# First loads on two queues, x split in quarters between bundles of scores, four scores kept back

## The chip, the cores and the metric

The kernel runs on one Trainium2 chip on 8 cores at once, with the same program on each. A core has TensorE (PE), VectorE (DVE), ScalarE (ACT), GpSimd (POOL) and SyncE (SP), which only issues transfers here. ScalarE issues transfers too, on a queue of its own. Each engine works through its own list in order and waits on semaphores. The metric is the device time of the slowest core in microseconds; lower is better.

## The reference

One layer of a hybrid streaming encoder on a prompt of 2048 tokens and 8 streams of 16 new tokens with 512 cached keys each. One projection of x (2064 tokens a core, 1024 features) feeds everything:

```
h = x @ w_in            # split: z_s, xbc, dt, q, k, v, z_a, qi, ki, wi
xbc = silu(causal_conv4(xbc));  dt = softplus(dt + bias);  y_ssd = chunked SSD scan (Mamba-2)
s = qi . ki  (8 indexer heads of 64)
score = sum_h wi_h * relu(s_h), masked by chunk;  pick the top 256 keys of each query (132 for new tokens)
att = softmax(q.k * scale - alibi) over the picked keys @ v, times silu(z_a)
y = LN(alpha * x + concat(y_ssd, att) @ w_out)
```

Each core has 256 prompt tokens of its own, its 16 new tokens, and, as the keys and the state need them, all 1792 tokens before its own.

## The kernel before

The change lies in the first of four stages, `stage_project`. It makes all projections that need every token, the indexer's scores, and the choice of keys, and it goes over to convolutions and the state.

Precision: a product of float32 values is made as three matmuls of "high" and "low" parts (`PARTS`). The high part of x or of a weight is a cast to F32R, the low part what is left of it. For x VectorE makes both (`x_part`, L1002 and L1006). For the early weights ScalarE casts (`high`, L737) and GpSimd subtracts (`low`, L963).

Groups: a group is one block of 128 weight columns (88 for `kdw`, which holds the indexer keys, dt and wi) against one cut of tokens: the own cut of 272 tokens, then 512, 512, 512 and 256 tokens before it. It has 24 matmuls: 8 slices of features times 3 products. They are numbered in order: 0 is kdw on the own tokens, 1 to 4 are the four query blocks `qi`, 5 is kdw on the first 512 tokens, 6 and 7 the block K 0 on the own and the first cut, 8 kdw on the second cut, 9 K 0, 10 kdw on the third, 11 K 0, 12 kdw on the fourth (256 tokens), 13 K 0, 14 to 18 block K 1, then V and others.

Scores: `units` holds the score work. The first 16 units are the new tokens against the cached keys (264 columns each), then 16 for each of the four cuts of keys (512 columns, 384 for half of those of the last cut), 80 in all. A unit is two matmuls on PE (L674), a relu on ScalarE (L889, two buffers) and a multiply and add into `S` on VectorE (L1081; the first head of each goes straight from PSUM, L1075). PE uses three PSUM banks for them in turn.

Order: every engine runs the same generator `schedule`. For each group PE makes the first half (`half`), then four scores, the second half (`group`), four scores. After a kdw group its keys are copied to all places and split (`keep_keys`: ScalarE L913, VectorE L1045), its 16 new units join the list `waiting`, and one group later the dt and wi columns are transposed (`rows`: PE L655, VectorE L1062). In `rows(0)` PE waits for `c_in` to reach 32, which two transfers of 16 each bring: `c_ident` (the identity matrix for the transposes) and `c_after` (a mask that is used much later, at L685):

```python
pe.wait_ge(evac, kdw_groups[k] + 1)
if k == 0:
    pe.wait_ge(c_in, 32)
wait(pe, dw_out, k)
```

The parts of x are split on VectorE ahead of groups 1, 4, 6 and 8 (`X_BEFORE`), each cut at once. VectorE also subtracts the low parts of the queries after groups 1 to 4 (L1015), and PE reuses the PSUM bank of group 1 for group 5 only after that.

Loads: SyncE issues own x and kdw in halves, then the query blocks with ident, `c_after` and the cached keys (`kc`) between them, the first cut of x after block 4, small constants, then all other weights, each when its slot is free. ScalarE issues the second, third and fourth cut of x after groups 0, 3 and 5, and the store of the new indexer keys `ki`. The weights of kdw land in rows of 88 columns inside slots of 128.

After the last unit VectorE runs `choose()`: the scores are padded (`pad`, a load issued by ScalarE with the last unit), turned into integer codes, and 33 rounds of bisection find the bar of each query, with ScalarE counting for one of the three score tiles. PE meanwhile goes on with groups 15 to about 60.

Of the kernel before, what the change touches and what calls it, by code (L numbers as in the profile page):

```python
# [22 lines left out]
P = 128  # L23
# [4 lines left out]
PAST = 512  # L28
OWN = SEQ // NCORES
OWNW = OWN + NT  # L30
# [188 lines left out]
NSW = 3  # L219
# [50 lines left out]
def stage_project(nc, b):  # L270

    with ExitStack() as ctx:
# [20 lines left out]


# [73 lines left out]
        x_own_in = [sem(f"x_own_in{i}") for i in range(2)]  # L368
# [3 lines left out]
        X_BY_POOL = ()  # L372
        X1_AFTER = 4
        X_AFTER = [0, 3, 5]
        X_BEFORE = {1: 1, 4: 2, 6: 3, 8: 4}
# [90 lines left out]
        def schedule(x_part, half, group, keep_keys, rows, unit, first_conv, high, silu_of, turn, state):  # L466
# [80 lines left out]
        with nc.Block() as block:  # L547
            @block.sync
            def _(sp):
                def load_w(blk, halves=(0, 1)):  # L550
# [4 lines left out]
                    for kh in halves:  # L555
                        kk = slice(4 * kh, 4 * kh + 4)
                        if kind == "kdw":
                            src, dst = ins["w_kdw"][:, kk, :], weight(2, slot)[:, kk, 0:NR]
                        else:
                            src, dst = ins["w_cols"][w_index(kind, i), :, kk, :], weight(2, slot)[:, kk, :]  # L560
                        sp.dma_start(dst, src).then_inc(w_in[slot][kh], 16)
                for kh in range(2):
                    kk = slice(4 * kh, 4 * kh + 4)
                    sp.dma_start(xo_raw[:, kk, :], ins["x_T"][:, kk, XO:TOK]).then_inc(x_own_in[kh], 16)
                    load_w(0, (kh,))
                for blk in range(1, NSW + NSX):
                    load_w(blk)
                    if blk == 1:
                        sp.dma_start(b.ident[:, :], ins["c_ident"]).then_inc(c_in, 16)
                        sp.dma_start(b.after[:, :], ins["c_after"]).then_inc(c_in, 16)  # L570
# [2018 lines left out]
```

## Time and profile before

| what | value |
|---|---|
| median of 3 runs | 860.99 us (859.43 to 862.7) |
| the profiled execution | 857.4 us, its span on the slowest core 855.6 us |
| spans of the 8 cores | 847.8 to 855.6 us |
| PE busy | 758.3 us (89% of the span) |
| VectorE busy | 611.9 us (72%) |
| ScalarE busy | 359.2 us (42%) |
| GpSimd busy | 220.9 us (26%) |
| HBM read, written | 59.54 MB, 14.54 MB |

The profile is of one execution, on its slowest core. Busy is the time in which an engine executed at least one instruction; it says nothing of whether the next instruction was late. The span runs from the first instruction to the last; the time of the execution is 1.8 us longer.

### The profile page before, as it was taken

The page shows a single profiled execution, that of the slowest core. Times are in us where ns is not written, and L with a number is a line of the kernel's source. Part 1 is how long each engine was busy: PE and PEld are TensorE (multiplying, and loading weights), DVE is VectorE, ACT ScalarE, POOL GpSimd, SP SyncE. Part 2 cuts the span into 40 slices and gives each one's busy share as a digit, 9 for nine tenths or more (in the row PEclk, how much of TensorE's full clock was granted, in tenths as well). Part 3 has the DMA queues.
Part 4 walks back from the last instruction along what each step waited for, and adds up shares of the span by engine and source line. Part 5 has one row for each costly group of instructions (what it writes and reads, how often), then busy time and mean ns, then how long its engine had stood idle before and what let it go on. Part 6 is the DMA issues. An engine that isn't in the chain of part 4 may idle for free. (4 is left out here: it accounts for less than half of the span.)

```text
span 855.6 us, 12025 instructions; the slowest of 8 cores (847.8 to 855.6 us)
## 1 busy us (share of the span) xinstructions
PE 758.3 (89%) x4652; PEld 661.7 (77%) x4652; DVE 611.9 (72%) x1010; ACT 359.2 (42%) x639; POOL 220.9 (26%) x145
## 2 busy tenths in 40 slices
PE   4657998999997999498899999789997999999993
PEld 4535677899897898487788988788796778777992
DVE  2666767799999999979987855435564777666454
ACT  3323454166445632433333222254343855566332
POOL 4330004010334059401011000076565900004002
PEclk9877999999999999889999999999999999999997
DMA  8830001211323045301111100176246000021721
GB/s 215 236 129 15 12 13 63 93 58 50 113 87 125 32 136 170 121 26 56 35 48 51 44 7 25 30 243 221 80 141 223 25 1 14 13 88 32 270 107 53
DMA packets 38393, 74.86 MB, mean 88 GB/s; under 512 B 6080, under 2 KB 16992, under 8 KB 36544
## 3 DMA queue, kind: packets, MB, share of 16 engines
q1 hardware_dynamic: 22928, 51.20, 18.8%
q10 hardware_dynamic: 15408, 22.89, 8.1%
q8 instruction: 37, 0.61, 0.3%
q14 instruction: 20, 0.16, 0.1%
HBM read 59.54 MB, written 14.54 MB: 87 GB/s over the span
## 5 line engine op out<-in xcount | busy, mean ns | idle before, releaser
L642 PE MATMUL PS<-x_xh,w_wh 128*128 128x512 f32 (+3 forms) x416 | 158.2, 380 | 15.8 <-DVE index_qs L1015 7.7
L642 PE MATMUL PS<-x_xh,w_wl 128*128 128x512 f32 (+3 forms) x416 | 154.9, 372 | 0.0
L642 PE MATMUL PS<-x_xl,w_wh 128*128 128x512 f32 (+3 forms) x416 | 154.7, 372 | 0.0
L963 POOL TENSOR_TENSOR w_wl<-w_raw_w_raw,w_wh 128x512 fp32r<-128x512 f32 (+1 forms) x54 | 82.6, 1537 | 133.5 <-ACT w_wh L737 131.3
L642 PEld LDWEIGHTS PS<-x_xh,w_wh 128*128 128x128 f32 (+1 forms) x416 | 80.2, 193 | 29.7 <-issue 12.5
L1095 DVE TENSOR_SCALAR_CACHE_REDUCE spare_spare<-index_S,all_few 128x2048 bf16<-128x2048 f32 (+1 forms) x66 | 99.3, 1542 | 0.0
L642 PEld LDWEIGHTS PS<-x_xl,w_wh 128*128 128x128 f32 (+1 forms) x416 | 79.8, 192 | 14.7 <-issue 1.0
L642 PEld LDWEIGHTS PS<-x_xh,w_wl 128*128 128x128 f32 (+1 forms) x416 | 80.1, 193 | 13.5 <-issue 0.8
L896 ACT ACTIVATE PS<-index_S,all_few 128x1920 f32<-128x1920 f32 (+1 forms) x33 | 61.6, 1867 | 57.9 <-DVE all_few L1104 41.7
L961 POOL CAST w_wh<-w_raw_w_raw 128x512 fp32r<-128x512 f32 x28 | 27.8, 994 | 217.1 <-DMA w_raw_w_raw<-in_w_cols 217.1
L1036 DVE SCALAR_TENSOR_TENSOR state_acc<-raw_raw,all_par,state_acc 128x512 f32<-128x512 f32 (+2 forms) x117 | 79.3, 678 | 4.2
L1765 POOL TENSOR_TENSOR w_wl<-w_raw_w_raw,w_wh 128x512 fp32r<-128x512 f32 x32 | 45.3, 1437 | 116.2 <-ACT w_wh L1657 116.2
L642 PE MATMUL PS<-own_xo_h,w_wh 128*128 128x272 f32 (+2 forms) x200 | 59.8, 299 | 12.3 <-POOL w_wl L963 12.3
L1081 DVE SCALAR_TENSOR_TENSOR index_S<-index_relu,all_wi,index_S 128x512 f32<-128x512 f32 (+2 forms) x70 | 46.8, 707 | 25.2 <-ACT index_relu L889 24.0
L2264 DVE TENSOR_TENSOR low_slots_ptl<-PS,top_slots_pth 128x512 fp32r<-128x512 f32 x62 | 41.7, 687 | 30.7 <-ACT top_slots_pth L2190 30.5
L642 PE MATMUL PS<-own_xo_h,w_wl 128*128 128x272 f32 (+2 forms) x200 | 58.9, 295 | 0.0
L642 PE MATMUL PS<-own_xo_l,w_wh 128*128 128x272 f32 (+2 forms) x200 | 58.8, 294 | 0.0
L889 ACT ACTIVATE index_relu<-PS 128x512 f32<-128x512 f32 (+2 forms) x70 | 36.6, 544 | 52.3 <-PE PS L674 36.6
L2190 ACT CAST top_slots_pth<-PS 128x512 fp32r<-128x512 f32 x62 | 35.3, 585 | 39.0 <-PE PS L2134 37.0
L642 PEld LDWEIGHTS PS<-own_xo_h,w_wh 128*128 128x128 f32 (+1 forms) x200 | 38.4, 192 | 13.3 <-POOL w_wl L963 12.7
L1033 DVE TENSOR_SCALAR state_acc<-raw_raw,all_par 128x512 f32<-128x512 f32 (+2 forms) x39 | 19.1, 490 | 31.1 <-ACT raw_raw L877 25.3
L1483 PE MATMUL PS<-own_xo_h,w_wh 128*128 128x272 f32 x128 | 40.4, 316 | 0.5 <-POOL w_wl L1765 0.5
(361 smaller groups left out, 1901.2 us busy)
## 6 DMA issues: line engine op xcount, KB each, us to landing
w_raw_w_raw<-in_w_cols SPq DMA_DIRECT2D x52, 256.0 KB, 3.7
w_raw_w_raw<-in_w_cols SPq DMA_DIRECT2D x16, 512.0 KB, 3.6
out_raw_raw<-in_w_out SPq DMA_DIRECT2D x8, 1024.0 KB, 6.0
x_raw_x_raw<-in_x_T ACTq DMA_DIRECT2D x2, 2048.0 KB, 14.6
raw_sp<-staged_st ACTq DMA_DIRECT2D x12, 256.0 KB, 2.2
raw_raw<-raw_sp ACTq DMA_DIRECT2D x8, 257.5 KB, 2.9
x_raw_x_raw<-in_x_T SPq DMA_DIRECT2D x1, 2048.0 KB, 17.4
v_sp<-staged_st ACTq DMA_DIRECT2D x8, 256.0 KB, 2.1
```

The costliest lines, as they stand in the source:

```text
L642: last = mm(PS[0:cols, i % 4, 0:w], weight(a, slot)[:, kt, 0:cols], x_of_tokens(x, kt, c0, w), start=(kt == 0 and n == 0), stop=(kt == KT ...
L889: ac(relu[0:SROWS[j], k % 2, 0:w], PS[0:SROWS[j], (4, 5, 7)[n % 3], 0:w], ACT.Relu).then_inc(relu_done, 1)
L896: ac(PS[:, 4:8, :].rearrange("p a c -> p (a c)")[:, 0:SEL[0][1]], codes, ACT.Sign, scale=-1.0, bias=cand[:, 0:1], accum_out=count[:, 0:1]) ...
L961: gp.tensor_copy(high_part, raw_part).then_inc(w_hi_by_pool, 1)
L963: gp.tensor_tensor(weight(1, slot)[:, kk, 0:cols], raw_part, high_part, ALU.subtract).then_inc(w_lo, 1)
L1036: v.scalar_tensor_tensor(dst, src[:, j:j + W], wgt[j], dst, ALU.mult, ALU.add).then_inc(conv, 1)
L1081: ins_ = v.scalar_tensor_tensor(to, src, by, to, ALU.mult, ALU.add)
L1095: v.tensor_scalar(spare[0:SROWS[j], j - 1, 0:SEL[j][1]], code_view(j, n), cand[0:SROWS[j], j:j + 1], None, ALU.is_ge, ALU.add, accum_out=c ...
L1483: last = mm(to, (wh, wl)[a][:, k % NSW, kt, :], (xo_h, xo_l)[q][:, kt, PRE - XO:], start=(kt == 0 and n == 0), stop=(kt == KT - 1 and n == 2))
L1765: gp.tensor_tensor(wl[:, s, kk, :], w_raw[:, s, kk, :], wh[:, s, kk, :], ALU.subtract).then_inc(w_lo, 1)
L2190: nc.scalar.copy(pt[0][:, s].rearrange("p h c -> p (h c)"), PS[:, PT_BANK[c % 3], :]).then_inc(pt_hi, 1)
L2264: v.tensor_tensor(pt[1][:, s].rearrange("p h c -> p (h c)"), PS[:, PT_BANK[c % 3], :], pt[0][:, s].rearrange("p h c -> p (h c)"), ALU.subt ...
```

## The change

Five things, all in `stage_project`:

1. The first loads go on two queues. SyncE issues own x in quarters (two slices of features each), the query blocks 2 and 4, ident, the cached keys, quarters 0 and 2 of the first cut of x, and only then `c_after`. ScalarE issues kdw and block 1 ahead of its first cast, block 3 ahead of the cast of block 1, and quarters 1 and 3 of the first cut ahead of the cast of block 2. kdw's parts are packed to 88 columns in SBUF (`weight_of`).
2. SyncE then waits for group 0's copy, stores `ki`, and issues the other loads in the order: block 5, second cut of x, small constants, block 6, third and fourth cut, the rest. ScalarE issues no more x.
3. x is split on VectorE in quarters (`x_piece`), placed by `X_PIECES`: key (i, 0) is ahead of group i, (i, 1) ahead of the first bundle of scores in group i, (i, 2) ahead of the second. PE waits for a quarter every two slices of features.
4. The split of the cached keys has its own place, after group 2 (`cached`); block 5 is cast after group 4.
5. `n_scores`: the second kdw group has no scores in its first place and four in its second; up to the last kdw group four a place, after it six. So four older units are left when a new set of keys comes.

```diff
+        ACT_LOADS, ACT_X = {0: (0, 1), 1: (3,)}, (1, 3)
+        X_PIECES = {(3, 0): [(1, 0), (1, 1)], (4, 0): [(1, 2)], (5, 0): [(1, 3)],
+                    (6, 1): [(2, 0)], (7, 1): [(2, 1)], (7, 2): [(2, 2)], (8, 1): [(2, 3)],
+                    (8, 2): [(3, 0)], (9, 1): [(3, 1)], (9, 2): [(3, 2)], (10, 1): [(3, 3)],
+                    (10, 2): [(4, 0), (4, 1)], (11, 1): [(4, 2)], (11, 2): [(4, 3)]}
+        CACHED_AFTER = 2
...
+        def n_scores(i, second):
+            if i == kdw_groups[1]:
+                return 4 if second else 0
+            return 6 if i > kdw_groups[-1] else 4
...
-                    highs.setdefault(landed_by(blk), []).append(blk)
+                    highs.setdefault(max(landed_by(blk), qi_groups[-1]), []).append(blk)
             waiting = []
-            x_part(0)
+            x_own()
             for i in ORDER:
-                if i in X_BEFORE:
-                    x_part(X_BEFORE[i])
+                for piece in X_PIECES.get((i, 0), ()):
+                    x_piece(*piece)
...
                 if waiting and i > qi_groups[-1]:
                     half(i)
-                    scores(waiting[:4])
-                    waiting = waiting[4:]
+                    for piece in X_PIECES.get((i, 1), ()):
+                        x_piece(*piece)
+                    scores(waiting[:n_scores(i, False)])
+                    waiting = waiting[n_scores(i, False):]
                 group(i)
+                if i == CACHED_AFTER:
+                    cached()
                 for blk in highs.get(i, ()):
                     high(blk)
+                for piece in X_PIECES.get((i, 2), ()):
+                    x_piece(*piece)
                 if i > qi_groups[-1]:
-                    scores(waiting[:4])
-                    waiting = waiting[4:]
+                    scores(waiting[:n_scores(i, True)])
+                    waiting = waiting[n_scores(i, True):]
...
+                for q in range(NPIECE):
+                    kk = slice(2 * q, 2 * q + 2)
+                    sp.dma_start(xo_raw[:, kk, :], ins["x_T"][:, kk, XO:TOK]).then_inc(x_own_in[q], 16)
+                load_w(2)
+                sp.dma_start(b.ident[:, :], ins["c_ident"]).then_inc(c_in, 16)
+                load_w(4)
+                sp.dma_start(kc, ins["kidx_T"]).then_inc(kc_in, 16)
+                c0, w = CUTS[1]
+                for q in range(NPIECE):
+                    if q not in ACT_X:
+                        kk = slice(2 * q, 2 * q + 2)
+                        sp.dma_start(x_raw[:, kk, c0:c0 + w], ins["x_T"][:, kk, c0:c0 + w]).then_inc(x_first_in[q], 16)
+                sp.dma_start(b.after[:, :], ins["c_after"]).then_inc(c_in, 16)
+                sp.wait_ge(evac, 1)
+                sp.dma_start(b.outs["ki"], kdw[0:ID, 0:OWNW]).then_inc(ki_st, 16)
+                load_w(NSW + NSX)
+                load_x(2)
...
+                load_w(NSW + NSX + 1)
+                load_x(3)
+                load_x(4)
...
+                        if kt % 2 == 0 and i in kdw_groups:
+                            pe.wait_ge(x_lo[kdw_groups.index(i)], kt // 2 + 1)
...
+                def cached():
+                    act.wait_ge(kc_in, 16)
...
                 def high(blk):
                     slot = SLOTS[blk][0]
-                    cols = NR if BLOCKS[blk][0] == "kdw" else P
+                    for early in ACT_LOADS.get(blk, ()):
+                        load_first(early)
+                    if blk == 2:
+                        c0, w = CUTS[1]
+                        for q in ACT_X:
...
-                    if i in X_AFTER:
-                        load_x(2 + X_AFTER.index(i))
...
-                    if n == 0:
-                        act.dma_start(b.outs["ki"], kdw[0:ID, 0:w]).then_inc(ki_st, 16)
...
+                def x_piece(k, q):
                     c0, w = CUTS[k]
+                    kk = slice(2 * q, 2 * q + 2)
+                    dve.wait_ge(x_first_in[q] if k == 1 else x_in[k], 16)
+                    v.tensor_copy(xh[:, kk, c0:c0 + w], x_raw[:, kk, c0:c0 + w]).then_inc(x_hi, 1)
+                    dve.wait_ge(x_hi, NPIECE * k + q + 1)
+                    v.tensor_tensor(xl[:, kk, c0:c0 + w], x_raw[:, kk, c0:c0 + w], xh[:, kk, c0:c0 + w],
                                     ALU.subtract).then_inc(x_lo[k], 1)
```

## Rows read from the trace of the kernel before

**Rows 1.** The page: span, busy shares, and the granted clock in 40 slices

```profile
span 855.6 us, 12025 instructions; the slowest of 8 cores (847.8 to 855.6 us)
...
PE 758.3 (89%) x4652; PEld 661.7 (77%) x4652; DVE 611.9 (72%) x1010; ACT 359.2 (42%) x639; POOL 220.9 (26%) x145
...
PEclk9877999999999999889999999999999999999997
```

**Rows 2.** Windows: stretch, length, busy us per engine, granted clock, DMA share, GB/s

```profile
0.00:10.07 10.07, 0.00 (x0) 0.00 (x0) 2.63 (x10) 1.77 (x2) 1.27 (x5) 1.00 0.72 170
10.07:30.88 20.81, 18.76 (x123) 17.93 (x123) 4.57 (x9) 9.54 (x20) 11.57 (x9) 1.00 0.95 264
38.52:42.97 4.45, 4.44 (x12) 2.59 (x12) 4.15 (x9) 2.14 (x5) 4.10 (x4) 0.64 0.56 122
60.00:70.00 10.00, 3.20 (x23) 2.20 (x22) 9.50 (x8) 1.94 (x6) 0.00 (x0) 0.78 0.18 61
70.00:80.00 10.00, 9.73 (x36) 7.31 (x34) 5.15 (x13) 2.63 (x7) 0.00 (x0) 0.71 0.01 2
```

**Rows 3.** PE's waits, 0 to 160 us: total us, times, longest

```profile
PE PS L642 <- POOL w_wl L963: 11.5, 2, 10.1
PE PS L674 <- ACT index_relu L889: 8.2, 5, 6.5
PE PS L642 <- DVE index_qs L1015: 7.7, 1, 7.7
PE PS L674 <- DVE index_qs L1015: 6.8, 1, 6.8
PE PS L674 <- DVE index_ks_c L1045: 3.4, 1, 3.4
PE PS L674 <- DVE index_ks_a L1045: 1.3, 1, 1.3
```

**Rows 4.** Timeline of VectorE: start, us, operation, count, idle before

```profile
30.73 2.29 DVE L1002 CAST x_xh<-x_raw_x_raw 128x4096 fp32r<-128x4096 f32 x1 [3.08 <-DMA x_raw_x_raw<-in_x_T]
...
33.05 4.43 DVE L1006 TENSOR_TENSOR x_xl<-x_raw_x_raw,x_xh 128x4096 fp32r<-128x4096 f32 x1
...
37.51 0.91 DVE L1015 TENSOR_TENSOR index_qs<-PS,index_qs 64x272 fp32r<-64x272 f32 x2
...
43.36 5.37 DVE L1006 TENSOR_TENSOR x_xl<-x_raw_x_raw,x_xh 128x4096 fp32r<-128x4096 f32 x1
...
68.41 1.87 DVE L1081 SCALAR_TENSOR_TENSOR index_S<-index_relu,all_wi,index_S 16x264 f32<-16x264 f32 x4
...
72.53 0.43 DVE L1062 COPY all_dw<-PS 128x24 f32<-128x24 f32 x4
...
89.29 2.88 DVE L1081 SCALAR_TENSOR_TENSOR index_S<-index_relu,all_wi,index_S 128x512 f32<-128x512 f32 x4
...
95.67 1.38 DVE L1045 TENSOR_TENSOR index_b_ks_b<-index_kdw,index_b_ks_b 64x512 fp32r<-64x512 f32 x2 [0.38 <-ACT index_b_ks_b L913]
```

**Rows 5.** Timeline of PE: half groups (L642) and bundles of scores (L674)

```profile
104.24 0.45 PE L642 MATMUL PS<-x_xh,w_wh 128*88 128x512 f32 x1
...
107.02 2.04 PE L674 MATMUL PS<-index_b_ks_b,index_qs 128*128 128x512 f32 x8
...
108.89 0.40 PE L642 MATMUL PS<-x_xh,w_wh 128*88 128x512 f32 x1
...
150.21 1.97 PE L674 MATMUL PS<-index_ks_c,index_qs 128*128 128x384 f32 x8
```

**Rows 6.** Timeline of ScalarE: last query weight cast, and the padding load

```profile
20.20 0.62 ACT L737 CAST extra_wh_x<-w_raw_x_w_raw_x 128x512 fp32r<-128x512 f32 x1 [0.17 <-DMA w_raw_x_w_raw_x<-in_w_cols]
...
152.79 0.34 ACTq L888 DMA_DIRECT2D pad_pad<-in_c_pad  x1
```

**Rows 7.** Timeline of VectorE: start of the selection and first convolution

```profile
157.99 2.16 DVE L1113 TENSOR_TENSOR index_S<-index_S,pad_pad 128x1920 f32<-128x1920 f32 x1 [3.08 <-DMA pad_pad<-in_c_pad]
...
344.74 0.42 DVE L1033 TENSOR_SCALAR state_acc<-raw_raw,all_par 128x275 f32<-128x275 f32 x1
```

More of the change, by code:

```diff
@@ L367, in stage_project @@
         CUTS = [OWN_CUT] + PRE_CUTS
-        x_own_in = [sem(f"x_own_in{i}") for i in range(2)]
+        NPIECE = KT // 2
+        x_own_in = [sem(f"x_own_in{i}") for i in range(NPIECE)]
+        x_first_in = [sem(f"x_first_in{i}") for i in range(NPIECE)]
         x_in = [sem(f"x_in{i}") for i in range(len(CUTS))]
@@ L464, in landed_by, with schedule @@
             return ORDER[at]
-        def schedule(x_part, half, group, keep_keys, rows, unit, first_conv, high, silu_of, turn, state):
+        def n_scores(i, second):
+            if i == kdw_groups[1]:
+                return 4 if second else 0
+            return 6 if i > kdw_groups[-1] else 4
+        def schedule(x_own, x_piece, cached, half, group, keep_keys, rows, unit, first_conv, high, silu_of, turn, state):
             def scores(us):
@@ L556, in load_w @@
                         kk = slice(4 * kh, 4 * kh + 4)
[L557 to L570, printed above, removed]
-                        sp.dma_start(kc, ins["kidx_T"]).then_inc(kc_in, 16)
-                    if blk == X1_AFTER:
-                        c0, w = CUTS[1]
-                        sp.dma_start(x_raw[:, :, c0:c0 + w], ins["x_T"][:, :, c0:c0 + w]).then_inc(x_in[1], 16)
+                        sp.dma_start(weight(2, slot)[:, kk, :], ins["w_cols"][w_index(kind, i), :, kk, :]
+                                     ).then_inc(w_in[slot][kh], 16)
@@ L641, in part_of_group @@
                         for n, (a, x) in enumerate(PARTS):
[L642 removed]
+                            last = mm(PS[0:cols, i % 4, 0:w], weight_of(blk, a)[:, kt, 0:cols],
                                       x_of_tokens(x, kt, c0, w), start=(kt == 0 and n == 0),
@@ L712, in state @@
                     last.then_inc(stated, 1)
-                schedule(nothing, half, group, nothing, rows, unit, first_conv, nothing, nothing, turn, state)
+                schedule(nothing, nothing, nothing, half, group, nothing, rows, unit, first_conv, nothing, nothing, turn, state)
             @block.scalar
@@ L938, in silu_of @@
                     ac(silu_target(i), acc(n)[:, 0:out_width(i)], ACT.Silu).then_inc(silu, 1)
-                schedule(x_part, nothing, group, keep_keys, nothing, unit, first_conv, high, silu_of, nothing, nothing)
+                schedule(nothing, nothing, cached, nothing, group, keep_keys, nothing, unit, first_conv, high, silu_of, nothing, nothing)
                 act.wait_ge(stated, len(x_of))
@@ L1050, in keep_keys, with cached @@
                     last.then_inc(k_lo, 1)
-                    if n == 0:
-                        dve.wait_ge(kc_hi, 1)
-                        for q in range(2):
-                            last = v.tensor_tensor(kis[q * ID:(q + 1) * ID, 1, 0:PAST], kc, kis[0:ID, 0, 0:PAST],
-                                                   ALU.subtract)
-                        last.then_inc(kc_lo, 1)
+                def cached():
+                    dve.wait_ge(kc_hi, 1)
+                    for q in range(2):
+                        last = v.tensor_tensor(kis[q * ID:(q + 1) * ID, 1, 0:PAST], kc, kis[0:ID, 0, 0:PAST],
+                                               ALU.subtract)
+                    last.then_inc(kc_lo, 1)
                 def rows(k):
@@ L1248, in turn @@
                                         ALU.mult).then_inc(xw_ready, 1)
-                schedule(x_part, nothing, group, keep_keys, rows, unit, decays, nothing, nothing, turn, nothing)
+                schedule(x_own, x_piece, cached, nothing, group, keep_keys, rows, unit, decays, nothing, nothing, turn, nothing)
 def pieces(n, w):
```

88 lines of the change are left out of this document (35 added, 53 removed).

## The prediction

> **What bounds the kernel now.** I read the views in this order. The page [rows 1] has TensorE (PE) busy 89% of the span, and its granted clock at 0.8 and 0.7 in the second to fourth slices of 21.4 us: the trouble is at the start. The windows [rows 2] place it: no matmul before 10.07 us, 3.20 of 10 us busy from 60 to 70. The list of PE's waits up to 160 us [rows 3] says who ended them: the split weights of GpSimd (11.5 us), the low parts of the indexer queries from VectorE (7.7 and 6.8), a relu (6.5 of 8.2 in one piece), and new keys three times (1.3, 1.3, 3.4). VectorE's rows [rows 4] show what stood in its way when the queries waited: x_part(1) from 30.73 us (2.29 + 4.43) before the first query subtraction at 37.51, x_part(2) with a subtraction of 5.37 from 43.36 before the last ones; x_part(3) came before the accumulations of scores at 68.41. PE takes its work in order, so all of it is lost.
>
> The last bundle of scores starts on PE at 150.21 us [rows 5]; ScalarE issues the load of the padding row with the last unit at 152.79 [rows 6]. From there another engine sets the pace: choose() begins when all 80 units are summed and that row has come, at 157.99, and the first convolution stands at 344.74 [rows 7], while PE has groups to fill the time. So **the number that counts is when the last score unit is done**, now 152.8 us. What comes later hangs on it, or on PE's groups, and should move as a block.
>
> **First loads.** The bytes stay: own x 1.13 MB, kdw weights 0.36, four query blocks 2.10, constants 0.26, x of the first 512 tokens 2.10. [Rows 2] give 170 GB/s up to 10.07 us and 264 up to 30.88. kdw is now first on ScalarE's queue beside own x on SyncE's, in rows of 1,408 B and not 352 in SBUF; PE may start between 7 and 10.07 us, I take 8. The fourth quarter of own x shares with 0.88 MB on the other queue: 2.0 MB at 170 GB/s are 12 us, 1 us for VectorE's pair, 1.4 for the matmuls: kdw's group ends near 15, the first query group near 18.5. Where in those bounds it falls changes nothing that follows, for this reason:
>
> **One wait is moved without being touched.** rows(0), PE's transposes after the first query group (L652), waits for c_in to reach 32, for ident and c_after both. Before, c_after was issued ahead of x. Now SyncE issues it behind its two quarters of x. Ahead of it on that queue are 1.13 + 1.05 + 0.07 + 0.13 + 1.05 = 3.4 MB, and ScalarE's queue has 2.46 MB at the same time. If they share equally it lands when all 5.95 MB have moved: 10.07 + (5.95 - 1.71)/0.264 = 26.1 us; with a microsecond of lag **27** (bounds: 22 if ScalarE's quarters go out late, 29). Behind rows(0) on PE are query groups 2 to 4; behind rows_turned on VectorE are the query subtractions and all quarters of x. So PE idles some 8 us. After the 7.65 us of before, its first half group took 4.45 us at a granted 0.64 [rows 2], against 2.78 us warm (104.24 to 107.02, [rows 5]): the lower level of 1.2 GHz, 1.7 us lost. Three query groups at 2 x 2.78 x 272/512 = 3.0 us and this loss end at 37.9, against 30.88 now.
>
> The Trainium skill ("DMA: Bandwidth & Descriptors", Issuing engines are not separate DMA queues) says that DMAs of all issuing engines run on the same 16 engines and interleave, so that a second issuer saves only issue time. By that rule the two queues bring x no sooner; the trace moved 264 GB/s with mostly one queue in use, and a sum of bytes over that rate comes to the same 26 us.
>
> **x in quarters.** A quarter is (2.29 + 4.43)/4 plus some 0.15 us for the extra pair, 1.85 us. VectorE after 27: rows 0.5, then query group 2 (PE 31.8, 0.9 for ScalarE's copies, 0.9 to subtract [rows 4]) to 33.6, the cached keys 1.4 (moved, the same work, as wide as [rows 4]'s keys), quarters 0 and 1 to 38.7, subtraction 39.6, quarter 2 41.5, subtraction 42.4, quarter 3 **44.3**. PE follows and ends kdw's second group 1.4 us later, at 45.7. In the old order PE's start of it was 38.5 and its second half had to wait for x_part(2) and 6.8 us of queries.
>
> **From there to the last score.** VectorE's price of a bundle of four units is 1.9 us at 264 columns and 2.9 at 512, keys 1.4, rows 0.45 [rows 4]; PE's is 2.8 for a half group and 1.9 for four scores [rows 5]. VectorE's column per group, PE's in brackets:
> i=5: four units end 48.3, ScalarE casts the keys, keys done 50.9.
> i=6: 1.85+2x1.9+0.45 = 6.1 (5.2). i=7: 2x1.85+1.9+2.9 = 8.5 (8.6). i=8: 2x1.85+2x2.9+1.4 = 10.9 (9.4). i=9: 2x1.85+2x2.9+0.45 = 9.95 (9.4). i=10: 1.85+2x0.95+2x2.9+1.4 = 10.95 (9.4). i=11: 2x0.95+5.8+0.45 = 8.15 (9.4, but PE is a bundle ahead by then). i=12: 5.8+1.4 = 7.2 (6.7). i=13: ten units, 2.9+6x0.7+0.45 + 1 for new keys = 8.6 (8.3). i=14: PE's again, two halves and eight units of 0.42: 9.0.
> 50.9 + 6.1+8.6+10.9+9.95+10.95+8.15+7.2+8.6+9.0 = 130.4; some 1.5 us more where ScalarE's casts stand between accumulations and keys: the last unit at **132 us**.
>
> What costs nothing in that list, with its cover: the four kept-back units (1.9 us on PE) stand where 1.3, 1.3 and 3.4 us were idle; without them those 6 us return. Keeping four back is made up by six a slot after the last kdw group, so the last unit stays in i=14. The second cut of x is held until kdw's group is out, near 23 us, lands when 8.6 MB have moved, near 37, and is read at 51; the third waits for the third group (32) and is read after 70. The store of ki leaves ScalarE, which then has nothing due. PE's column alone would give about 82 from 45.7, VectorE's 80: neither is free.
>
> **Sum.** 152.8 - 132 = 20.8 us. The profiled execution took 857.4 us (span 855.6); 857.4 - 20.8 = 836.6. The median shown is 3.6 us above it, so **840 us**.
>
> **Rivals.**
> *c_after is early.* If SyncE's queue passes ScalarE's, c_after lands near 21, and rows(0) waits only for ScalarE's copy behind its last query cast (20.20 + 0.62 + 0.4 us, [rows 6]). The same list then ends kdw's second group near 39: 7 us more, 833. For: no row shows two loaded queues sharing. Against: nothing favours one queue. Chance 0.15.
> *The relay of relus is the pace.* There are two relu buffers: accumulation k frees one, and ScalarE needs perhaps 0.8 us with its signals for relu k+2 while VectorE does k+1 in 0.72. Each of the 64 wide units may cost 0.1 more, 6.4 us, and VectorE runs longer beside GpSimd (5.37 against 4.43 for the same subtraction [rows 4]), 2 to 4 us. 840 + 9 = 849, at most 852. Against: the four at 89.29 took 2.88 in one piece. Chance 0.19.
> *TensorE stays at its lower level* (the other side). From 70 to 80 us the granted clock was 0.71 though PE was 97% busy [rows 2]. If a PE fed by VectorE in bits stays there, a half group costs 4.5 to 5.1 us and not 2.8: 20 halves by 2.2 and 64 wide units by 0.3 are 63 us more. It decides once a third of the stretch is low (21 us); two thirds give 840 + 42 = 882. Against: from the fifth slice on, with waits of 1.3 us in it, the page has 9s [rows 1]. Chance 0.06.
> The Trainium skill ("TensorE: Matmul & The Clock Gate", HAM oscillation) holds that a PE made to wait at every tile falls back each time. The trace shows that for 7.65 us and not for 1.3; by that rule this rival needs long waits.
> *Nothing is left of it.* Something in the selection or the convolutions that does not move takes the gain: 861. I find none; 0.05.
>
> **Numbers.** Forecast 0.55, rivals 0.15, 0.19, 0.06, 0.05. 0.5% is 4.3 us, about what can be told from no change. Faster: 0.55 + 0.15 + 0.18 = 0.88; same 0.05 + 0.01; slower 0.06. c_after's bounds (22 and 29) give 835 to 842 for the forecast; the relay reaches 852 and the early case 831: the range is 831 to 852.
>
> **What will show it.** Right: PE idle some 8 us before L652's transposes at 27, ended by c_after's landing; kdw's second group ending near 46; VectorE near full from 45 to 115 us; no wait for new keys over 1 us; the padding load at 132; 187 us from its landing to the first convolution, as before. Wrong: a granted clock under 0.9 between 50 and 130 us, four accumulations over 3.2 us, or a first convolution less than 15 us earlier than 344.7.

## The result, and the profile after

The changed kernel takes 852.1 us (median of 5 runs, 847.54 us the fastest) where the kernel before took 862.1 beside it. The ratio is 0.9867, 95% interval 0.9835 to 0.9898, which is 11.5 us of 862.1; it leaves out the executions in which the cores of a die ran at a lower granted clock than the others, and of the profiles of runs 2 and 5 below, which are of that kind, only the first 145 us are used. The forecast was 840 in a range of 831 to 852, so the median lies at the range's upper edge. The direction was right, and the last score unit did set what followed; the gain is a little over half of the 20.8 us that the sum gave. The profiled execution took 847.54 us, and its page answers to [rows 1]:

```profile
span 845.7 us, 12059 instructions; the slowest of 8 cores (834.8 to 845.7 us)
...
PE 755.5 (89%) x4652; PEld 658.8 (78%) x4652; DVE 620.8 (73%) x1038; ACT 358.9 (42%) x639; POOL 213.7 (25%) x145
...
PEclk9999999999999999799999999999899999999997
```

The 28 more instructions of VectorE are the quarters. The low slices at the start (8, 7 and 7 before) are gone. The slowest core is now another one (core 5); the core read before is core 3, so all that follows compares core 3 with core 3, or the mean of all eight with the mean of all eight. Here are eight points of the argument on core 3, in us from its first instruction. The first column answers to [rows 4, 6, 7].

```
                                          before  forecast  after
PE, rows(0): transposes start             21.35   27        26.41
VectorE, keys of cut 1: subtraction       60.32   49.5      51.32
VectorE, keys of cut 2                    95.67   75.1      77.84
VectorE, keys of cut 3                   116.28   96.0     102.66
VectorE, keys of cut 4                   134.06  111.35    120.99
ScalarE, padding load (last unit)        152.79  132       142.20
VectorE, first convolution               344.74  324       332.58
span of core 3                           855.6   834.8     844.2
```

(The forecast of the key subtractions is the prediction's own sum at the start of each; 324 and 834.8 are before less 20.8.) Over the eight cores the padding load comes 10.5 us earlier, the first convolution 11.0, the matmul behind it that reads `c_after` 9.9, and the span is 11.2 shorter. What was won by the last score unit was handed on as a block, as the prediction had it. So the missing 10 us of core 3 must lie in the first 142 us, and the table says where: 1.8 us by cut 1, 0.9 more to cut 2, 3.9 to cut 3, 3.0 to cut 4, 0.6 to the end, 10.2 in all.

PE's waits of core 3, 0 to 160 us, as [rows 3] (total us, times, longest):

```profile
PE PS L668 <- DVE own_xo_l L1018: 12.2, 4, 7.8
PE PS L668 <- DVE x_xl L1027: 3.9, 2, 2.7
PE PS L700 <- DVE index_S L1097: 3.7, 2, 2.6
PE PS L681 <- DMA all_after<-in_c_after: 3.4, 1, 3.4
PE PS L700 <- ACT index_relu L923: 3.2, 4, 1.5
PE PS L700 <- DVE index_ks_c L1066: 2.4, 1, 2.4
```

The waits for queries (7.7 and 6.8) and the long relu wait (6.5) are gone, and of the three waits for new keys only the last is left. Two are new: c_after, which was foreseen, and `index_S` L1097, which was not. That one is the product of VectorE that reads a score straight from PSUM, done for the first head of each new set of keys. The windows of the same core (length, busy us of PE, PEld, VectorE, ScalarE, GpSimd, granted clock, DMA share, GB/s), as [rows 2]:

```profile
0.00:10.07 10.07, 1.82 (x7) 1.46 (x8) 2.95 (x12) 2.78 (x4) 2.06 (x6) 1.00 0.76 184
10.07:30.88 20.81, 13.41 (x79) 12.48 (x80) 6.82 (x15) 7.23 (x18) 10.12 (x8) 1.00 0.94 257
60.00:70.00 10.00, 10.00 (x48) 7.22 (x46) 8.97 (x14) 3.94 (x9) 0.00 (x0) 1.00 0.09 30
70.00:80.00 10.00, 10.00 (x45) 7.55 (x45) 9.38 (x14) 6.52 (x12) 0.00 (x0) 1.00 0.00 0
80.00:90.00 10.00, 7.45 (x29) 5.41 (x28) 9.28 (x16) 2.88 (x5) 0.00 (x0) 0.81 0.07 26
90.00:100.00 10.00, 10.00 (x39) 6.90 (x38) 6.83 (x11) 3.85 (x7) 0.00 (x0) 0.85 0.01 2
120.00:130.00 10.00, 6.86 (x25) 5.47 (x24) 7.50 (x10) 2.78 (x6) 2.85 (x3) 0.68 0.05 7
```

From 60 to 80 us PE is full at a granted clock of 1.00, where it was 32% busy at 0.78 and then at 0.71. But there are new low stretches at 80 to 100 and at 120 to 130. PE's timeline (start, us, operation, idle before) shows how the first of them begins:

```profile
82.49 1.54 PE L700 MATMUL PS<-index_b_ks_b,index_qs 128*128 128x512 f32 x6
86.59 1.22 PE L700 MATMUL PS<-index_b_ks_b,index_qs 128*128 128x512 f32 x2 [2.55 <-DVE index_S L1097]
87.61 0.79 PE L681 MATMUL PS<-all_ident,index_kdw 88*128 88x88 f32 x4
88.11 0.71 PE L668 MATMUL PS<-x_xh,w_wh 128*88 128x512 f32 x1
88.62 0.63 PE L668 MATMUL PS<-x_xh,w_wl 128*88 128x512 f32 x1
89.05 0.63 PE L668 MATMUL PS<-x_xl,w_wh 128*88 128x512 f32 x1
```

After three scores of the new keys PE stands for 2.55 us, and the twelve matmuls of the next half group start 0.43 us apart, 512 columns at 1.2 GHz, and not 0.23 as those before: 2.4 us more. VectorE's timeline says what PE waited for, and what VectorE lost in turn:

```profile
81.12 2.89 DVE L1103 SCALAR_TENSOR_TENSOR index_S<-index_relu,all_wi,index_S 128x512 f32<-128x512 f32 x4
83.93 0.69 DVE L1025 CAST x_xh<-x_raw_x_raw 128x1024 fp32r<-128x1024 f32 x1
84.65 1.23 DVE L1027 TENSOR_TENSOR x_xl<-x_raw_x_raw,x_xh 128x1024 fp32r<-128x1024 f32 x1
85.79 1.40 DVE L1097 TENSOR_SCALAR index_S<-PS,all_wi 128x512 f32<-128x512 f32 x2
87.11 0.74 DVE L1103 SCALAR_TENSOR_TENSOR index_S<-index_relu,all_wi,index_S 128x512 f32<-128x512 f32 x1
88.48 0.75 DVE L1103 SCALAR_TENSOR_TENSOR index_S<-index_relu,all_wi,index_S 128x512 f32<-128x512 f32 x1 [0.62 <-ACT index_relu L923]
...
94.45 2.90 DVE L1103 SCALAR_TENSOR_TENSOR index_S<-index_relu,all_wi,index_S 128x512 f32<-128x512 f32 x4 [3.01 <-ACT index_relu L923]
```

The quarter of x at place (9, 2), cut 3's quarter 2 (83.93 to 85.8), stands ahead of the two products at 85.79. There are three PSUM buffers for scores; until the first product is out PE can write no fourth score. Later VectorE waits 0.62 and 3.01 us for scores that the slow PE had not made. All eight cores stood 2.5 to 2.6 us at this place, but core 5 did not fall to the lower level behind it: its matmuls of 512 columns come 0.23 us apart.

```profile
85.20 0.73 PE L700 MATMUL PS<-index_b_ks_b,index_qs 128*128 128x512 f32 x2 [2.50 <-DVE index_S L1097]
...
86.32 0.40 PE L668 MATMUL PS<-x_xh,w_wl 128*88 128x512 f32 x1
86.55 0.40 PE L668 MATMUL PS<-x_xl,w_wh 128*88 128x512 f32 x1
```

### The profile page after: what moved, and what is told of

Same layout as the page of the kernel before. It is cut to its first block and busy times, and to the rows that moved or that the text cites. A ratio compares the mean times of both kernels' runs of the same rounds, so it can differ in the third digit from the quotient of the medians.

```text
span 845.7 us, 12059 instructions; the slowest of 8 cores (834.8 to 845.7 us)
## 1 busy us (share of the span) xinstructions
PE 755.5 (89%) x4652; PEld 658.8 (78%) x4652; DVE 620.8 (73%) x1038; ACT 358.9 (42%) x639; POOL 213.7 (25%) x145
## 3 DMA queue, kind: packets, MB, share of 16 engines
q1 hardware_dynamic: 24032, 54.06, 20.3%
## 5 line engine op out<-in xcount | busy, mean ns | idle before, releaser
L668 PE MATMUL PS<-x_xh,w_wh 128*128 128x512 f32 (+3 forms) x416 | 156.2, 375 | 14.2 <-ACT staged_st L882 5.4
L668 PE MATMUL PS<-x_xh,w_wl 128*128 128x512 f32 (+3 forms) x416 | 152.8, 367 | 0.0
L994 POOL TENSOR_TENSOR w_wl<-w_raw_w_raw,w_wh 128x512 fp32r<-128x512 f32 (+1 forms) x54 | 79.0, 1471 | 134.1 <-ACT w_wh L773 131.8
L668 PEld LDWEIGHTS PS<-x_xh,w_wh 128*128 128x128 f32 (+1 forms) x416 | 78.7, 189 | 28.7 <-issue 7.1
L992 POOL CAST w_wh<-w_raw_w_raw 128x512 fp32r<-128x512 f32 x28 | 24.2, 864 | 212.2 <-DMA w_raw_w_raw<-in_w_cols 212.2
L668 PE MATMUL PS<-own_xo_h,w_wh 128*128 128x272 f32 (+2 forms) x200 | 61.6, 308 | 14.1 <-DVE own_xo_l L1018 10.3
L1103 DVE SCALAR_TENSOR_TENSOR index_S<-index_relu,all_wi,index_S 128x512 f32<-128x512 f32 (+2 forms) x70 | 48.7, 732 | 8.6 <-ACT index_relu L923 7.2
```

Of the source, the lines that this page charges most:

```text
L668: last = mm(PS[0:cols, i % 4, 0:w], weight_of(blk, a)[:, kt, 0:cols], x_of_tokens(x, kt, c0, w), start=(kt == 0 and n == 0), stop=(kt == K ...
L994: gp.tensor_tensor(weight_of(blk, 1)[:, kk, :], raw_part, high_part, ALU.subtract).then_inc(w_lo, 1)
L1103: ins_ = v.scalar_tensor_tensor(to, src, by, to, ALU.mult, ALU.add)
```

## The experiments

The means quoted are over the eight cores of a run's profile: "rows(0)" is the start of its transposes on PE, "last unit" the padding load. For the kernel before they are 20.7 and 151.2, after the change 25.8 and 140.7. Run 12 is the changed kernel once more: 26.5 and 140.3, which shows how far two runs of one kernel differ. Ratios are against the kernel before, with their 95% interval.

**1. c_after early.** The load goes out right behind ident.

```diff
                 sp.dma_start(b.ident[:, :], ins["c_ident"]).then_inc(c_in, 16)
+                sp.dma_start(b.after[:, :], ins["c_after"]).then_inc(c_in, 16)
...
-                sp.dma_start(b.after[:, :], ins["c_after"]).then_inc(c_in, 16)
                 sp.wait_ge(evac, 1)
```

> The changed kernel with one line moved: c_after is issued right behind ident, ahead of x. Theory A (the moved wait costs what it lasts): rows(0) on PE then waits for no transfer, the 3.4 to 5 us of idle before L681 go, the second kdw group and the last score unit come 3 to 4 us earlier, ratio to the kernel before 0.983. Theory B (c_after was the reason why the forecast of 20.8 us came out as about 11): the last unit comes 7 us or more earlier, ratio 0.978. Theory C (the order of the quarters on VectorE paces the stretch anyway): the start moves and the last unit does not, ratio 0.987 as with the change.

Measured: rows(0) at 23.1, last unit at 135.4 (5.3 us earlier), ratio 0.9853 [0.9818, 0.9889] where the change has 0.9867. That lies between the theories (3 to 4 us, and 7 or more). The wait is real and costs more at the last unit than the 3.4 us that PE stood on core 3. It is not the whole delay of rows(0), which is still 2.4 us later than in the kernel before. In the ratio only 1 to 2 us arrive, within its interval.

**2. No scores kept back.** `n_scores` returns 4 always, the rest of the change stands.

```diff
-            if i == kdw_groups[1]:
-                return 4 if second else 0
-            return 6 if i > kdw_groups[-1] else 4
+            return 4
```

> The changed kernel with n_scores always 4 (no units kept back for new keys, four before the second half of kdw's second group). Theory A (keeping back is worth the waits it covers): PE waits again 1.3, 1.3 and 3.4 us for new keys, and the last unit comes 4 to 6 us later, ratio 0.993. Theory B (PE waits for VectorE in other places in any case, so that keeping back only moves the wait): the last unit comes within 1.5 us of the changed kernel's, ratio 0.987 to 0.989.

Measured: last unit 143.7 (3.0 us later than in the changed kernel), ratio 0.9922 [0.9896, 0.9948]. The waits for new keys are back (1.6, 1.3 and 3.4 us on core 3). The six microseconds that the prediction laid to the four units are three, less than the 4 to 6 expected here and more than the 1.5 of the other theory.

**3. The loads only.** Old places and whole cuts of x, four scores a slot: only loads, cached keys and query casts are as changed.

```diff
-        X_PIECES = {(3, 0): [(1, 0), (1, 1)], (4, 0): [(1, 2)], ...
+        X_PIECES = {(k, 0): [(n, q) for q in range(NPIECE)] for k, n in ((1, 1), (4, 2), (6, 3), (8, 4))}
# and n_scores returns 4 always, as in run 2
```

> Only the loads of the change: x is split whole cut by whole cut ahead of groups 1, 4, 6 and 8 as before, and four scores a place. Theory A (the gain comes from the placing of x and scores on VectorE): the query subtractions again stand behind the first cut, PE idles 6 to 8 us twice, the last unit comes within 3 us of the kernel before, ratio 0.997 to 1.00. Theory B (two queues bring x so much sooner that the loads are most of the gain): ratio 0.990 or less.

Measured: last unit 154.2, 3.0 us later than before; ratio 1.0046 [1.0021, 1.0071]. So the new loads, with c_after's wait in them, are a small loss by themselves, and the whole gain, 13.5 us at the last unit, is in the places of x on VectorE and the units kept back (3.0 us of it by run 2). PE's waits on core 3 are the old ones again, with c_after's on top:

```profile
PE PS L695 <- DVE index_qs L1031: 9.0, 1, 9.0
PE PS L695 <- ACT index_relu L918: 8.6, 5, 7.6
PE PS L676 <- DMA all_after<-in_c_after: 4.1, 1, 4.1
PE PS L695 <- DVE index_ks_c L1061: 3.4, 1, 3.4
```

**4. The quarter behind the bundle.** The quarters at the places (7, 2), (9, 2) and (11, 2) go behind the second bundle of scores of their group, and no longer ahead of it.

```diff
-                    (6, 1): [(2, 0)], (7, 1): [(2, 1)], (7, 2): [(2, 2)], (8, 1): [(2, 3)],
+                    (6, 1): [(2, 0)], (7, 1): [(2, 1)], (7, 3): [(2, 2)], (8, 1): [(2, 3)],
# and (9, 2) -> (9, 3), (11, 2) -> (11, 3); a place (i, 3) behind scores()
```

> The changed kernel with three quarters of x moved from ahead of the bundle with the first heads of new keys to behind it, in groups 7, 9 and 11. VectorE does the same work. Theory A (PE loses time because it waits 2.6 us for VectorE's first products of new keys, L1097, and then runs at a lower granted clock, 0.83 to 0.91 on seven of eight cores from 80 to 100 us): the waits on L1097 are under 1 us in sum, the granted clock is 1.00 there, the last unit comes 4 to 6 us earlier, ratio 0.982. Theory B (the sum of VectorE's work is the pace and the clock of PE hardly matters): the last unit comes less than 1.5 us earlier, ratio 0.986 to 0.988.

**5. The wait filled.** Nothing is moved. PE runs 20 more matmuls of 128 columns, whose result nobody reads, ahead of the wait for VectorE's first product in group 9.

```diff
                 def unit(n, j, c0, w, h):
+                    if n >= 3 and unit_list[n - 3][3] == 0 and n - 3 == 32:
+                        for _ in range(20):
+                            mm(PS[:, 6, 384:512], qs[:, 0, 0:P], keys(c0, w)[:, 0, 0:P], start=True, stop=True)
                     if n >= 3 and unit_list[n - 3][3] == 0:
```

> The changed kernel and 20 matmuls of 128 columns whose result nobody reads, ahead of the one wait of the third new set of keys for VectorE (unit 35, where PE idles 2.5 us). They add work and change no order. Theory A (the idle stretch costs mostly by the lower clock behind it): the granted clock from 80 to 100 us is 1.00 on all cores instead of 0.89 in the mean, and the padding load comes 1.5 to 2.5 us earlier than 140.7 (mean over the cores). Theory B (PE at either clock waits for VectorE anyway): it comes within 0.7 us of 140.7 or later. Ratio in both cases 0.984 to 0.988, too close to tell.

Measured, 4 and 5 together, for they part the wait from the clock. In run 4 the last unit is at 139.3 and the ratio 0.9877 [0.9843, 0.9911]; in run 5 it is at 139.6 and 0.9885 [0.985, 0.9921]. From the keys of cut 2 to those of cut 3 they take 21.3 and 21.9 us where the changed kernel takes 23.8 (means). The window 80 to 90 us of core 3, in run 4:

```profile
80.00:90.00 10.00, 9.08 (x40) 6.24 (x39) 9.72 (x17) 3.13 (x6) 0.00 (x0) 1.00 0.07 26
```

and in run 5:

```profile
80.00:90.00 10.00, 9.67 (x55) 7.89 (x54) 9.73 (x17) 2.97 (x6) 0.00 (x0) 1.00 0.08 28
```

Run 5 is the telling one. It gives PE more to do and changes nothing in any order, and still it is 1.9 us faster in that stretch, with a granted clock of 1.00 from 80 to 100 us on all eight cores: the lower level after the wait was a cost of its own. At the last unit 1.1 us is left, 0.7 against run 12, which is near what two runs of one kernel differ by; 1.5 to 2.5 had been expected. Run 4 takes nearly all of the wait away too and gains hardly more, 1.4 us where 4 to 6 had been expected, because with the quarter of place (7, 2) behind its bundle the stretch from cut 1 to cut 2 became 1.6 us longer (28.1 against 26.5). Neither can be told from the changed kernel in the time of the run.

**7. c_after early, and only the two later quarters behind.** Run 1's edit; the quarters of places (9, 2) and (11, 2) behind their bundles as in run 4, that of (7, 2) left where the change has it. (There is no run 6.)

> Both mends that helped, in their best form: c_after right behind ident, and the quarters of x of groups 9 and 11 behind the bundle with the first heads (the one of group 7 stays ahead, since moving it made the stretch from the first to the second new keys 1.6 us longer). If the two add up (5.3 and about 3 us at the last unit): padding load at 132.5 in the mean over the cores, ratio 0.977 to 0.981. If PE and VectorE are by then equally full and one gain eats the other: 134.5 to 135.5, ratio 0.984.

Measured: last unit 132.6, ratio 0.9776 [0.9748, 0.9804], 842.3 us. The two gains add up as expected: 2.8 us more than run 1 has. Core 3 in the window that was at 0.81:

```profile
80.00:90.00 10.00, 10.00 (x47) 7.16 (x46) 9.69 (x18) 4.45 (x8) 0.00 (x0) 1.00 0.01 2
```

**8. One queue.** All the first loads on SyncE's queue, in the order of their use; ScalarE issues none.

```diff
-        ACT_LOADS, ACT_X = {0: (0, 1), 1: (3,)}, (1, 3)
+        ACT_LOADS, ACT_X = {}, ()
# SyncE: own x q0, q1, kdw half 0, q2, q3, kdw half 1, query block 1, ident, c_after,
#        cached keys, query blocks 2 to 4, the four quarters of x
```

> The changed kernel with all first loads on SyncE's queue, in the order of the kernel before (own x and kdw in turn, block 1, ident, c_after, cached keys, blocks 2 to 4, the quarters of x), all else as changed. To be held against the run with c_after early (padding load 135.4, ratio 0.985). Theory A (both issuers feed the same engines, a second queue brings nothing): padding load 134.5 to 136.5, ratio 0.984 to 0.987. Theory B (the second queue brings the first weights and x sooner): 138 or later, ratio 0.989 or more.

Measured: rows(0) at 20.3, last unit 133.8, ratio 0.9769 [0.9744, 0.9794], against 23.1, 135.4 and 0.9853 of run 1, which has the same c_after but two queues. The intervals don't touch: the loads on two queues cost something here, where one theory had no difference and the other a gain. Queue and order change together in this run, as own x and kdw now come in turn; run 11 below takes x alone.

**9. Quarters or whole cuts.** x of the first 512 tokens in quarters as changed; the three later cuts each in one piece of four quarters at (7, 1), (9, 1), (11, 1), between the same bundles.

> The changed kernel with cuts 2 to 4 of x split whole, four quarters in a row, ahead of the first bundle of groups 7, 9 and 11; the first cut stays in its quarters between the queries. The work of VectorE is the same. Theory A (a block of 7.5 us on VectorE starves PE of relus, which quarters avoid): PE waits 3 to 5 us at each of the two 512 cuts, the padding load comes 4 to 7 us later than 140.7, ratio 0.992 to 0.995. Theory B (what helped was only getting the first cut and the queries out of each other's way): within 1.5 us of 140.7, ratio 0.987 to 0.989.

Measured: last unit 150.9, ratio 0.9992 [0.9972, 1.0013]: all of the gain is gone. One row of PE's waits on core 3 has it:

```profile
PE PS L698 <- ACT index_relu L921: 11.5, 5, 5.1
```

A whole cut keeps VectorE from the accumulations for 7.5 us (56.16 to 63.7 on core 3), the two relu buffers stay full, and PE stops behind them. Spreading the work is worth 10.2 us, where 4 to 7 had been expected; moving it between the bundles is worth nothing without that. The granted clock from 50 to 80 us falls too, to 0.89 to 0.99 by core from 0.98 to 1.00; how the 10.2 us divide between wait and clock is not shown.

**10. One queue, and the quarters behind.** Run 8's loads with run 7's quarters.

> First loads on SyncE's queue alone, and the quarters of x of groups 9 and 11 behind the bundle with the first heads. If the two gains add (133.8 at the padding load with one queue, 2.8 us less for the quarters behind): 131 in the mean over the cores, ratio 0.973 to 0.976. If the quarters behind only help a late start: 133 or more, ratio 0.977.

**11. x on one queue.** Run 1, with the four quarters of x all on SyncE's queue and the early weights on both.

> The run with c_after early (two queues, padding load 135.4), but all four quarters of the first cut of x on SyncE's queue; the early weights stay split over both. Theory A (ScalarE's two quarters of x overtake the last query block, which SyncE's queue still holds, so that ScalarE's copy of group 0 and rows(0) come late): rows(0) at 21 us or earlier instead of 23.1, padding load at 133.5 to 134.5. Theory B (it is the early weights on ScalarE's queue that slow own x down): rows(0) stays at 22.5 or later, padding load 135 or later.

**12. The changed kernel again**, beside the last three.

> The changed kernel itself, beside the two others on one chip. Padding load at 140 to 141.5 in the mean over the cores, rows(0) at 25.5 to 26.5, ratio 0.985 to 0.989.

Measured: run 10 has the last unit at 132.1 and 0.9771 [0.9731, 0.9811], 840.5 us; run 11 has rows(0) at 22.2, the last unit at 134.0 and 0.9816 [0.9782, 0.9851]; run 12 repeats the change with 140.3 and 0.988 [0.9846, 0.9914]. Run 10 missed its expectation: what runs 7 and 8 gain does not add up, and 7, 8 and 10 are one result, 2.2 to 2.3% faster than the kernel before and about 1% faster than the changed one. Run 11 lies between 1 and 8. Its last unit came as theory A had it (133.5 to 134.5), its rows(0) as neither had (21 or earlier, 22.5 or later). One cause is in ScalarE's timeline, its copy of the first kdw group, which rows(0) reads. In run 1, on core 3:

```profile
22.73 0.62 ACT L773 CAST extra_wh_x<-w_raw_x_w_raw_x 128x512 fp32r<-128x512 f32 x1 [0.72 <-DMA w_raw_x_w_raw_x<-in_w_cols]
23.26 0.37 ACT L871 COPY index_kdw<-PS 88x272 f32<-88x272 f32 x1
```

in run 11:

```profile
19.92 0.37 ACT L871 COPY index_kdw<-PS 88x272 f32<-88x272 f32 x1
```

and in run 8:

```profile
19.45 0.38 ACT L876 COPY index_kdw<-PS 88x272 f32<-88x272 f32 x1
```

ScalarE works in order, and the copy stands behind the cast of the last query block. With x on both queues, ScalarE's quarters of x share the bandwidth with the last query block, which is still waiting on SyncE's queue, and that block is cast and the copy made later, though x itself isn't read before 33 us in the changed kernel. Core 3 shows this larger than it is. Over the eight cores the last query block lands at 22.0, 20.5 and 19.0 us in runs 1, 11 and 8, and the copy starts at 22.7, 21.2 and 19.6, so that x makes 1.5 us of it and not 3.3. PE's own first query group, which rows(0) follows too, ends at 22.6, 22.3 and 19.5. In run 11 that group ends after the copy has begun, and rows(0) wins only 0.9 us over run 1. The rest comes from own x: its last quarter lands at 14.9 and 15.0 us in runs 1 and 11 and at 11.0 in run 8, and VectorE's four splits of it on core 3 start, first and last, in run 1:

```profile
L1018 DVE TENSOR_TENSOR own_xo_l<-xo_raw_xo_raw,own_xo_h x4: 732/734/734, 7.7 to 16.4; 128x552 fp32r<-128x552 f32 x4
```

and in run 8:

```profile
L1023 DVE TENSOR_TENSOR own_xo_l<-xo_raw_xo_raw,own_xo_h x4: 732/733/734, 4.6 to 10.8; 128x552 fp32r<-128x552 f32 x4
```

Runs 11 and 8 themselves can't be told apart: their intervals overlap, and the last unit stands at 134.0 and 133.8.

## Why the prediction was right or wrong, point by point

**What bounds it, and the block.** Right. The last score unit set what followed: 10.5 us there, 11.0 at the first convolution, 11.2 of span. On cores 4, 5 and 7 VectorE waited 5.5, 5.7 and 3.2 us at 339 to 343 for a copy of ScalarE (`raw_raw` L836) ahead of a convolution (before, 1.4 and 2.2 on two cores); the mean span shows no loss by it.

**First loads.** PE starts at 7.79 us (8 taken). But it then waited three times more for quarters of own x, and its first query group ended at 23.0, not 18.5. The sum of bytes over the rate was right for the whole and wrong for the quarters: the fourth landed at 15.9 us on core 3 (12 taken), as it shared with the other queue's blocks for longer than the 2.0 MB counted. "Where in those bounds it falls changes nothing" held only while c_after was late; without that wait the loads decide when rows(0) starts (runs 11 and 8).

**c_after.** Right in place and nearly in size: it went out at 13.3 us, took 13.0 to land, and rows(0) began at 26.41 (27 forecast, 24.3 to 27.0 by core). That PE would stand 8 us was wrong, for it came to the wait later: it stood 3.4. The rival "c_after is early" did not come true on any core; run 1 makes it by hand and finds it worth 5.3 us at the last unit (7 forecast).

**Keys of cut 1, 1.8 us late.** The lower level after the wait was charged to the first matmuls behind rows(0). It came there on cores 1, 4, 6 and 7, where the matmuls of 272 columns behind rows(0) stood 0.23 us apart, but not on core 3. There it came one group further on: PE, which then followed VectorE's quarters, stood 2.72 us for the third of them and ran its last half group of kdw at 1.2 GHz.

```profile
41.61 0.56 PE L668 MATMUL PS<-x_xh,w_wh 128*88 128x512 f32 x1 [2.72 <-DVE x_xl L1027]
41.96 0.63 PE L668 MATMUL PS<-x_xh,w_wl 128*88 128x512 f32 x1
42.39 0.63 PE L668 MATMUL PS<-x_xl,w_wh 128*88 128x512 f32 x1
```

That quarter took 3.24 us where the two before had taken 1.92 and the forecast 1.85, with GpSimd busy beside it:

```profile
35.99 1.23 DVE L1027 TENSOR_TENSOR x_xl<-x_raw_x_raw,x_xh 128x1024 fp32r<-128x1024 f32 x1
...
38.19 1.08 DVE L1025 CAST x_xh<-x_raw_x_raw 128x1024 fp32r<-128x1024 f32 x1
39.30 2.16 DVE L1027 TENSOR_TENSOR x_xl<-x_raw_x_raw,x_xh 128x1024 fp32r<-128x1024 f32 x1
```

**The columns per group: the step that failed.** The prices in them were right: a quarter 0.69 + 1.23, four units 2.89, keys 1.38. The sum took for each group but one the longer of VectorE's column and PE's, as if the two ran side by side and PE stayed at its upper level. They wait for each other inside a group, and such a wait can cost more than it lasts. In groups 9 and 10 (3.9 us of the 10.2) the quarter stood ahead of the two products that PE needs first: VectorE then idled 0.62 and 3.01 us and 0.38 for the keys' cast, 4.0 in all. In groups 11 and 12 (3.0 us on core 3, 2.0 in the mean) it idled 1.06 and 0.42, and four accumulations beside GpSimd took 4.37 and not 2.89:

```profile
113.38 2.90 DVE L1103 SCALAR_TENSOR_TENSOR index_S<-index_relu,all_wi,index_S 128x512 f32<-128x512 f32 x4 [1.06 <-ACT index_relu L923]
116.69 4.37 DVE L1103 SCALAR_TENSOR_TENSOR index_S<-index_relu,all_wi,index_S 128x512 f32<-128x512 f32 x4 [0.42 <-ACT index_relu L923]
```

Those are 1.5 + 1.5 us.

What was wait and what was clock in groups 9 and 10, the eight cores part. From the keys of cut 2 to those of cut 3 the forecast had 20.9 us. The changed kernel took 21.9 on core 5, 23.3 to 23.5 on cores 0, 2, 4 and 7, and 24.8 on cores 1, 3 and 6; the granted clock from 80 to 100 us was 1.00, 0.91 and 0.83 in the same order, behind the same wait. Run 5, which fills the wait, takes 21.9 on every core, and run 7, which takes it away, 21.3 in the mean. So of the mean of 23.8 us the lower level behind the wait is 1.9, the place of the quarter by itself 0.6, and 0.4 stay unexplained. The larger part of the miss in this stretch is a clock that the sum held for constant.

From the keys of cut 2 to those of cut 4 run 7 takes 37.5 us, the changed kernel 41.1, the forecast 36.3. That run 7 has its last unit on core 3 at 131.57, where the forecast had 132, is chance and no proof of the sum. Its rows(0) stands there at 21.65, and the 132 were reckoned from 27; for a c_after that comes early the prediction had 7 us less.

**The assumption on waits.** That waits of 1.3 us leave the clock alone was the wrong question, since the new wait was 2.55 us. It held in the changed kernel at 1.17 us on core 3 (109.81), but not in run 10, where the matmuls of 512 columns behind a wait of 1.43 us at 48.72 came 0.43 us apart. On seven of eight cores the granted clock from 80 to 100 us was 0.83 to 0.91 after it; on core 5, 1.00. The rival "TensorE stays at its lower level" was right in kind at three places (42, 88, 120 to 130 us) and wrong in size: it held for nothing like a third of the stretch. By the Trainium skill ("TensorE: Matmul & The Clock Gate", HAM oscillation) a PE that waits at every tile falls back each time; the trace agrees at 2.55 and 2.72 us of idle on core 3 and not at 2.50 on core 5, and runs 4 and 5 show 1.00 once the wait is gone or filled. The prediction weighed that rule against the 7.65 and 1.3 us of the old order, and did not look for the wait that the new order itself makes.

**The relay of relus.** Refuted in the form that it had: bundles take 2.89 us, not 2.9 + 0.4. Its second half, VectorE beside GpSimd, was about right: 1.5 and 1.3 us in the two places shown, and 1.0 more at the fourth quarter (42.43, 2.95 us). Its price of 849, at most 852, is about where the result came, but by another way. Run 9 shows when the two relu buffers do decide: at a piece of 7.5 us.

**The signs named beforehand.** Of those for being right, the end of PE's wait by c_after came (26.41), and the stretch from VectorE's start on the padded scores to the first convolution kept its length (185.5 us, 186.8 before). kdw's second group ended at 48.3 and not 46, one wait for keys lasted 2.4 us where none was to exceed 1, and the padding load stood at 142.2 and not 132. All three signs of being wrong came: a granted clock of 0.81 and 0.85 from 80 to 100 us and 0.68 from 120 to 130, four accumulations in 4.37 us, and a first convolution only 12.2 us earlier.

**Keeping back.** The mechanism held, the size was 3.0 us (run 2) and not 6, and the last set of keys still made PE wait 2.4 us: four scores cover 1.9 us, and at that place PE had caught up.

**The two queues.** The rule of the Trainium skill ("DMA: Bandwidth & Descriptors", Issuing engines are not separate DMA queues) that a second issuer brings no bandwidth agrees with the trace: core 3 moved 184 GB/s up to 10.07 us and 257 to 30.88, against 170 and 264 in [rows 2]. The forecast took from it that two queues are neutral. Runs 1, 11 and 8 show that they are not (0.9853, 0.9816, 0.9769): the total is the same, and the order of landing is no longer the order of need.

What stays open. The 5.3 us of run 1 at the last unit become 1 to 2 us in the ratio, which is made of each execution's slowest core. In the mean span of all eight cores over the same executions run 1 is 14.7 us under the kernel before and run 12 10.8, so 3.9 us arrive; why the slowest core shows less is not shown.

Where the gains of runs 7 and 8 go in run 10 can be said, but the cause was not tested. The keys of cut 1 stand at 46.1, 44.0 and 43.9 in runs 7, 8 and 10, those of cut 2 at 73.9, 72.7 and 73.4: the stretch between takes 27.8, 28.7 and 29.6 us where the changed kernel takes 26.5. In it PE waits for relus, and the half group behind runs at the lower level. On core 3 of run 10:

```profile
48.72 0.82 PE L707 MATMUL PS<-index_kis,index_qs 128*16 128x264 f32 x4 [1.43 <-ACT index_relu L930]
...
51.02 0.63 PE L675 MATMUL PS<-x_xh,w_wl 128*128 128x512 f32 x1
51.45 0.63 PE L675 MATMUL PS<-x_xl,w_wh 128*128 128x512 f32 x1
```

## What to carry to other kernels

When two in-order engines feed each other, the longer of two columns per stage is only a lower bound: walk through one stage instruction by instruction, and ask of each inserted piece which result of its engine the other engine needs next, and how many buffers lie between. Cut long helper work into pieces shorter than what the buffers cover (here 1.9 us against 7.5, worth 10 us). Look at each piece that stands ahead of the first result of a new stage: of three such pieces two, moved together, were better behind it, and the third made its stretch 1.6 us longer (runs 7 and 4). Price a wait with the clock behind it, which here cost three times what the wait did (1.9 us against 0.6). Where loads share the bandwidth, one queue in the order of need beat two by under 1% here, and a small constant that shares a counter with an early one has to travel with it.

## What the runs showed of the hardware

The length of PE's idle time alone didn't say whether its clock fell. On core 3 PE stood 3.42 us before rows(0), and the 272-column matmuls behind it still came 0.13 us apart (2.4 GHz); 2.72 us before 41.61 and 2.55 before 86.59 were followed by 1.2 GHz. At the same rows(0) core 0 kept the upper level behind 3.90 us, and core 1 fell behind 2.48. Nor did the work ahead of the wait say it: before 22.99 PE had run without a stop from 17.15, before 86.59 it had been full since 60 us, and before 41.61 it had run in bits behind VectorE.

At the very start the listed granted clock doesn't show the level. From 7.79 us the matmuls of 272 columns came 0.23 us apart (1.2 GHz), in windows listed at 1.00, and the spacing became 0.13 only near 21.3:

```profile
21.10 0.38 PE L668 MATMUL PS<-own_xo_l,w_wh 128*128 128x272 f32 x1
21.32 0.29 PE L668 MATMUL PS<-own_xo_h,w_wh 128*128 128x272 f32 x1
21.45 0.29 PE L668 MATMUL PS<-own_xo_h,w_wl 128*128 128x272 f32 x1
```

Before the change, on the same core, it rose near 17.8, after 7.7 us with one stop of 1.41; after it took 13.3 us with stops of 0.46, 3.50 and 0.48, the waits for the quarters of own x. An early start in bits bought no earlier warm clock: PE began 2.3 us sooner and ended its first query group 2.3 us later (22.99 against 20.71).
